# Last feed-forward: high and low activations side by side, one product of 512 columns for both

**Trace summary.** The page is one execution under the profiler, slowest core; times in us unless marked ns, Lnnn a source line. Parts: engine busy times, 40 slices in busy tenths (PEclk is TensorE's granted clock), DMA queues, the critical chain, the costliest instruction groups (busy, mean ns, idle before and its releaser), DMA issues.

```text
span 2474.9 us, 43865 instructions
## 1 busy us (share of the span) xinstructions
PE 2332.1 (94%) x18452; PEld 1975.0 (80%) x18452; DVE 1496.0 (60%) x2463; ACT 963.0 (39%) x1640; POOL 76.4 (3%) x148
## 2 busy tenths in 40 slices
PE   8999999999999988877879999999999999999998
PEld 6788789788888766667767888888888887778997
DVE  5647477655577667766545655566654444575654
ACT  2344136523222566442324523223423222455542
POOL 0000000000000000000000000000000000000000
PEclk9999999999999999898989999999999999999999
DMA  8324535344456211000003344445343444213653
GB/s 307 111 85 171 200 107 185 111 139 153 145 184 207 105 52 35 1 4 21 4 3 136 128 145 137 152 171 171 128 152 131 151 153 165 76 35 126 219 187 134
DMA packets 55923, 311.04 MB, mean 126 GB/s; under 512 B 5936, under 2 KB 9392, under 8 KB 28080
## 3 DMA queue, kind: packets, MB, share of 16 engines
q1 hardware_dynamic: 32944, 224.75, 26.2%
q0 software_dynamic: 20736, 75.51, 9.2%
q10 hardware_dynamic: 2048, 7.98, 0.8%
HBM read 307.16 MB, written 1.05 MB: 125 GB/s over the span
## 4 chain that ended last, share of the span: by engine, by line
PE 82%; DVE 10%; ACT 4%; issue 3%; DVEq 0%; DMA 0%; SPq 0%; ACTq 0%
PE bank L1680 16%; PE bank L1683 16%; PE bank L1687 16%; PE bank L1525 7%; PE bank L1522 2%; PE bank L1775 2%; PE bank L1493 1%; PE bank L1500 1%; PE bank L1496 1%; PE bank L1310 1%; PE bank L1317 1%; PE bank L1313 1%; PE bank L1386 1%; PE bank L1621 1%; PE bank L1380 1%
## 5 line engine op out<-in xcount | busy, mean ns | idle before, releaser
L2858 DVE TENSOR_TENSOR w_lo<-ring,w_hi 128x1024 fp32r<-128x1024 f32 (+1 forms) x195 | 232.2, 1192 | 375.1 <-ACT w_hi L2262 375.1
L1680 PE MATMUL bank<-ffn_x_hi,w_hi 128*128 128x512 f32 x984 | 383.0, 389 | 0.0
L1683 PE MATMUL bank<-ffn_x_lo,w_hi 128*128 128x512 f32 x984 | 382.8, 389 | 0.0
L1687 PE MATMUL bank<-ffn_x_hi,w_lo 128*128 128x512 f32 x984 | 382.8, 389 | 0.0
L2262 ACT ACTIVATE w_hi<-ring 128x1024 fp32r<-128x1024 f32 (+1 forms) x195 | 200.2, 1028 | 261.3 <-PE bank L1683 230.3
L2762 DVE SCALAR_TENSOR_TENSOR ms<-mod_rows,c_silu 128x1024 f32<-128x1024 f32 x216 | 263.5, 1220 | 1.9
L1680 PEld LDWEIGHTS bank<-ffn_x_hi,w_hi 128*128 128x128 f32 x984 | 184.7, 188 | 38.8 <-DVE w_lo L2858 0.6
L1687 PEld LDWEIGHTS bank<-ffn_x_hi,w_lo 128*128 128x128 f32 x984 | 184.7, 188 | 38.6
L1683 PEld LDWEIGHTS bank<-ffn_x_lo,w_hi 128*128 128x128 f32 x984 | 184.7, 188 | 38.0
L1680 PE MATMUL bank<-ffn_h_hi,w_hi 128*128 128x512 f32 x484 | 189.1, 391 | 0.0
L1687 PE MATMUL bank<-ffn_h_hi,w_lo 128*128 128x512 f32 x484 | 188.3, 389 | 0.0
(11 more groups left out here) (544 smaller groups left out, 5162.8 us busy)
## 6 DMA issues: line engine op xcount, KB each, us to landing
ring<-in_stream SPq DMA_DIRECT2D x211, 1024.0 KB, 4.9
mod_rows<-in_mod_stream POOLq DMA_DIRECT2D x144, 512.0 KB, 3.9
one_const<-in_one ACTq DMA_DIRECT2D x1, 1665.0 KB, 15.0
mix_const<-in_two ACTq DMA_DIRECT2D x1, 1440.0 KB, 6.7
win_const<-in_win ACTq DMA_DIRECT2D x1, 1216.0 KB, 5.2
x<-in_x SPq DMA_DIRECT2D x4, 256.0 KB, 4.7
c_silu<-in_c SPq DMA_DIRECT2D x1, 1024.0 KB, 9.8
x<-in_x SPq DMA_DIRECT2D x1, 1024.0 KB, 25.0
```

The lines of the kernel that those rows point to most:

```text
L1680: mm = pe.matmul(bank[:, 0:tok], w_high, hi, start=k == 0, stop=False)
L1683: mm = pe.matmul(bank[:, 0:tok], w_high, lo, start=False, stop=False)
L1687: mm = pe.matmul(bank[:, 0:tok], w_low, hi, start=False, stop=last)
L2858: V.tensor_tensor(low[:, 0:h.nk, :], raw_half(h), high[:, 0:h.nk, :].bitcast(F32), ALU.subtract).then_inc(sem("w_split"), 1)
```

**Starting point.**

| | before |
|---|---|
| time, median of 3 (lowest to highest) | 2477.74 us (2472.57 to 2481.58) |
| the profiled execution: time, span | 2476.65 us, 2474.9 us |
| granted TensorE clock over the span | 0.974 |
| PE busy | 2332.1 us (94%) |
| DVE busy | 1496.0 us (60%) |
| ACT busy | 963.0 us (39%) |
| chain that ended last | PE 82%, DVE 10%, ACT 4%, issue 3% |

**Computes.**

```
def swiglu(h, w_in, w_out):
    gate, up = jnp.split(h @ w_in, 2, axis=-1)
    return (jax.nn.silu(gate) * up) @ w_out
...
        x = x + 0.5 * m_lat[:, 8] * swiglu(modulate(rms_norm_2(x), m_lat[:, 6], m_lat[:, 7]), ffn_in[l, 1], ffn_out[l, 1])
...
    return rms_norm_2(x, final_gain)
```

**Change tried.** The low part of an activation is written into columns 256 to 511 of the tensor whose columns 0 to 255 hold the high part. One matmul of 512 columns multiplies a high weight block by both, into both halves of a bank; the low weight block by the high activations goes to columns 0 to 255 as before. On the way out, ACT copies columns 256 to 511 of the bank to SBUF and DVE adds columns 0 to 255; Silu, the product and the hidden follow from the sum. In the down projection DVE adds the two halves of a bank to x by two operations. The split weights now lie in ffn_h_lo alone, high part and low part both.

```diff
@@ -622,8 +622,12 @@
 
         def last_half(n):
 
-            s = n % LAST_SPLITS
-            return [ph5[name][:, 4 * s:4 * s + 4, SEQ:TOK].rearrange("p c (k m) -> p c k m", m=P) for name in ("h_hi", "h_lo")]
+            at = 4 * (n % LAST_SPLITS)
+            return [ph5["h_lo"][:, k:k + 2, :].rearrange("p c (k m) -> p (c k) m", m=P) for k in (at, at + 2)]
+
+        def low_columns(name, kc):
+
+            return ph5[name + "_hi"][:, kc, SEQ:TOK]
 
         def scaled_of(which):
             return chunks_of["scaled"] if which == (1, 0) else hn
...
@@ -1586,20 +1586,83 @@
                 for c in range(ADDED, KC):
                     sum_squares(c, token_parts(SEQ, layer))
 
+            def last_ffn(tok):
+
+                halves = halves_of[3]
+                b_h, b_w = tally("hidden", FFC), tally("w_split", len(halves))
+                parts = [slice(0, tok)]
+
+                def enter(n):
+                    pe.wait_ge(sem("w_split"), b_w + n + 1)
+                    tile_no[0] = halves[n].tile + 1
+                    if halves[n].m == 1:
+                        release_tile()
+
+                def products(n, kc, bank, both, begins, ends):
+
+                    high, low = (t[:, kc, :] for t in last_half(n))
+                    mm = pe.matmul(bank[:, :], high, both, start=begins, stop=False, skip_group_check=True)
+                    if kc == 0:
+                        first(mm)
+                    mm = pe.matmul(bank[:, 0:tok], low, both[:, 0:tok], start=False, stop=ends, skip_group_check=True)
+                    if kc == 0 and n > 0:
+
+                        mm.then_inc(sem("w_used"), 1)
+                    return mm
+
+                taken = [take_bank() for _ in range(2)]
+                keep_busy(taken[0][0], WARM)
+                for kc in range(KC):
+                    wait_normed(kc)
+                    for n, (bank, full) in enumerate(taken):
+                        if kc == 0:
+                            enter(n)
+                        mm = products(n, kc, bank, ph5["x_hi"][:, kc, :], kc == 0, kc == KC - 1)
+                        if kc == KC - 1:
+                            mm.then_inc(full, 1)
+                for n, h in enumerate(halves):
+                    if n < 2:
+                        continue
+                    enter(n)
+                    if h.kind != "out":
+                        bank, full = take_bank()
+                        for kc in range(KC):
+                            mm = products(n, kc, bank, ph5["x_hi"][:, kc, :], kc == 0, kc == KC - 1)
+                        mm.then_inc(full, 1)
+                        continue
+                    if h.k0 == 0 and h.m == 0:
+                        pair = [take_bank() for _ in range(2)]
+                    bank, full = pair[h.m]
+                    summing = h.k0 + h.nk == FFC and h.m == 1
+                    if summing and h.c == 3:
+                        sum_squares(0, parts)
+                    if summing and h.c == KC - 1:
+                        sum_squares(ADDED, parts)
+                    for kc in range(h.nk):
+                        k = h.k0 + kc
+                        if summing and h.c == KC - 1 and kc == h.nk - 2:
+                            sum_squares(KC - 2, parts)
+                        if h.c == 0:
+                            pe.wait_ge(sem("hidden"), b_h + k + 1)
+                        mm = products(n, kc, bank, ph5["h_hi"][:, k, :], k == 0, k == FFC - 1)
+                    if k == FFC - 1:
+                        mm.then_inc(full, 1)
+                sum_squares(KC - 1, parts)
+
             def ffn(layer, which, tok):
 
-
+                if (layer, which) == (1, 1):
+                    return last_ffn(tok)
...
@@ -2267,7 +2330,7 @@
                 act.wait_ge(slot_loaded[h.tile % RING], 16 * (h.tile // RING + 1))
                 if n >= LAST_SPLITS:
                     act.wait_ge(sem("w_used"), used + n - LAST_SPLITS + 1)
-                nc.scalar.activation(last_half(n)[0][:, 0:h.nk // 2], raw_last(h), ACT.Copy).then_inc(sem("w_hi_ready"), 1)
+                nc.scalar.activation(last_half(n)[0][:, 0:h.nk, :], raw_half(h), ACT.Copy).then_inc(sem("w_hi_ready"), 1)
 
             def norm_stage(kind, which, tok, summed):
                 exp_and_ln()
@@ -2536,6 +2599,12 @@
             def ffn(layer, which, tok):
                 halves = halves_of[2 * layer + which]
                 b_g, b_p, b_u = tally("gate_ready", FFC), tally("product_ready", FFC), tally("w_used", len(halves) - 1)
+                two_columns = (layer, which) == (1, 1)
+
+                def copy_low(to):
+
+                    bank, _ = full_bank()
+                    nc.scalar.activation(to, bank[:, SEQ:TOK], ACT.Copy).then_inc(sem("low_copied"), 1)
                 other_table()
 
                 act.wait_ge(sem("normed"), tally.seen["normed"])
@@ -2556,13 +2625,21 @@
                         split_high(halves, EARLY + 1, b_u)
                     elif EARLY + 1 < n + 1 < len(halves):
                         split_high(halves, n + 1, b_u)
-                    if h.kind == "gate":
+                    if h.kind == "gate" and two_columns:
+                        copy_low(ffn_gate[:, h.c % 2, SEQ:TOK])
+                        act.wait_ge(sem("gate_summed"), h.c + 1)
+                        nc.scalar.activation(ffn_gate[:, h.c % 2, 0:tok], ffn_gate[:, h.c % 2, SEQ:TOK],
+                                             ACT.Silu).then_inc(sem("gate_ready"), 1)
+                    elif h.kind == "gate":
                         bank, free = full_bank()
                         nc.scalar.activation(ffn_gate[:, h.c % 2, 0:tok], bank[:, 0:tok], ACT.Silu).then_inc(sem("gate_ready"), 1)
                         act.wait_ge(sem("gate_ready"), b_g + h.c + 1)
                         act.nop().then_inc(free, 1)
                     elif h.kind == "up":
-                        turns.next()
+                        if two_columns:
+                            copy_low(ffn_hidden[:, h.c % 2, SEQ:TOK])
+                        else:
+                            turns.next()
                         act.wait_ge(sem("product_ready"), b_p + h.c + 1)
                         nc.scalar.activation(ph5["h_hi"][:, h.c, 0:tok], ffn_hidden[:, h.c % 2, 0:tok],
                                              ACT.Copy).then_inc(sem("hidden_hi"), 1)
@@ -2865,7 +2942,7 @@
                     split_base[0] = tally("w_hi_ready", len(halves))
                 dve.wait_ge(sem("w_hi_ready"), split_base[0] + n + 1)
                 high, low = last_half(n)
-                V.tensor_tensor(low[:, 0:h.nk // 2], raw_last(h), high[:, 0:h.nk // 2].bitcast(F32),
+                V.tensor_tensor(low[:, 0:h.nk, :], raw_half(h), high[:, 0:h.nk, :].bitcast(F32),
                                 ALU.subtract).then_inc(sem("w_split"), 1)
 
             def norm(kind, which, tok, summed=None):
@@ -2893,7 +2970,8 @@
                 def low_part(n):
                     kc, cols = chunks[n]
                     dve.wait_ge(sem("x_hi_ready"), b_hi + n + 1)
-                    V.tensor_tensor(to["x_lo"][:, kc, cols], scaled[:, kc, cols], to["x_hi"][:, kc, cols].bitcast(F32),
+                    low = low_columns("x", kc) if which == (1, 6) else to["x_lo"][:, kc, cols]
+                    V.tensor_tensor(low, scaled[:, kc, cols], to["x_hi"][:, kc, cols].bitcast(F32),
                                     ALU.subtract).then_inc(sem("normed"), 1)
 
                 for n, (kc, cols) in enumerate(chunks):
@@ -3350,10 +3428,18 @@
                 next_parts = token_parts(tok, (layer, which) != (1, 1))
                 ends = ends_by_tokens(layer, which)
                 b_g, b_p, b_h = tally("gate_ready", FFC), tally("product_ready", FFC), tally("hidden_hi", FFC)
+                two_columns = (layer, which) == (1, 1)
+
+                def add_columns(to, n):
+
+                    bank, free = full_bank()
+                    dve.wait_ge(sem("low_copied"), n + 1)
+                    link(V.tensor_tensor(to, to, bank[:, 0:SEQ], ALU.add))
+                    dve.nop().then_inc(free, 1)
 
                 def hidden_low(c):
                     dve.wait_ge(sem("hidden_hi"), b_h + c + 1)
-                    V.tensor_tensor(ph5["h_lo"][:, c, 0:tok], ffn_hidden[:, c % 2, 0:tok],
+                    V.tensor_tensor(low_columns("h", c) if two_columns else ph5["h_lo"][:, c, 0:tok], ffn_hidden[:, c % 2, 0:tok],
                                     ph5["h_hi"][:, c, 0:tok].bitcast(F32), ALU.subtract).then_inc(sem("hidden"), 1)
 
                 for n, h in enumerate(halves):
@@ -3374,8 +3460,16 @@
                         t = side.take()
                     if t is not None:
                         modulate(t, [2 * h.m, 2 * h.m + 1] if h.kind == "out" else [2 * (h.kind == "up") + h.m])
-                    if h.kind == "gate":
+                    if h.kind == "gate" and two_columns:
```

(33 more changed lines are left out.)

**After the run.** Run time went up by 1.4%.

| | before | after |
|---|---|---|
| time, median of 4 (lowest to highest) | 2475.86 us (2472.57 to 2481.58) | 2509.61 us (2507.04 to 2516.67) |
| the profiled execution: time, span | 2476.65 us, 2474.9 us | 2516.67 us, 2514.8 us |
| PE busy | 2332.1 us (94%) | 2346.6 us (93%) |
| DVE busy | 1496.0 us (60%) | 1517.2 us (60%) |
| ACT busy | 963.0 us (39%) | 974.1 us (39%) |

The ratio is 1.0141, 95% interval 1.0121 to 1.0161: 34.9 us slower on 2475.9 (30 to 40); the two medians lie 33.8 us apart.

A forecast was written before the change was run, and what follows sets the result against it. TensorE bounded the last feed-forward before; the change's ACT-DVE loop would set the pace. Groups 23 us, modulation sums 9 to 10, down projection minus 2, end 0.5: plus 30 on 2478, 2508 us, range 2495 to 2516.

The forecast's parts named there:

- The wide product saves 0.013 us a block: Last feed-forward: one wide product replaces two narrow ones, 0.013 us less for each of 528 weight blocks, about 7 us.
- The loop of high split, low split, add and Silu: Gate and up halves: these run in series across ACT and DVE; a gate half needs 2.99 us, an up half 3.44.
- A group takes 13.7 us: Two gate and two up halves: 13.5 us, about 13.7 with handoffs; about ten groups lose 2.2 to 2.3 each, 23 us.
- The modulation sums: Gate and up halves: eight sums stand in the loop too, about 1.2 us each, adding 9 to 10 us.
- The lead of the splits: Gate and up halves: gives little, since TensorE starts half n+3 as soon as step n splits it; no size given.
- The down projection saves 2 us: Down projection of the last feed-forward: free of the loop, so it saves 2 us.
- the end gains 0.5: End of the kernel: one more DVE operation adds 0.5 us.
- The way to the other side: Last feed-forward: overlap keeps TensorE fed, 2478 - 7 + 1 = 2472 us; chance of faster 0.06, same 0.04.

**Why the prediction was right.**

**The main cause.** A half is 128 output columns, and ACT and DVE split the weights of each into a high and a low part in advance. The change made Silu wait for DVE's add. In DVE's order that add stands behind the low split of the weights three halves ahead, which needs ACT's high split, and ACT's next high split stands behind Silu. So the two engines take turns, a group of four halves takes 14.07 us where TensorE needs 11.3, and TensorE waits for split weights though DVE is busy for little more than half of the time. With the order of the same operations changed (copy and add ahead of the splits) the kernel took 2471.09 us, ratio 0.9974 (0.9959 to 0.999), instead of 2509.61. With the kernel before left as it was, but Silu made to wait until DVE had drained, it took 2497.5 us, ratio 1.0099 (1.0073 to 1.0124).

**Slower, by 30 us.** Forecast 2508 us (2495 to 2516), measured 2509.61. The time came closer than the loss: 30 us were forecast on top of 2478, and 34.9 (30 to 40) measured on 2475.9, so a part of the closeness is luck. Point by point:

- *The wide product saves 0.013 us a block, 7 us in all, if nothing else bounds.* From start to start a wide product takes 0.227 us and a narrow one 0.120, not the 0.224 and 0.119 that the forecast took from counts, but the difference is right: 0.360 us a block before, 0.347 with the order changed so that TensorE bounds. That kernel came out 6.4 us faster than before (0.0026 x 2476; 2.5 to 10). The Trainium skill, "Perfetto Trace Analysis", Optimizing Tensor Performance, says that larger matmuls are more efficient than smaller ones. The trace agrees, with 3.7% of a block (0.013 of 0.360); in the gate and up halves of the changed kernel it doesn't help, since TensorE no longer sets the pace there.
- *The loop of high split, low split, add and Silu.* Shown, by opening it and by closing it in the other kernel.
- *A group takes 13.7 us.* It took 14.07, and this term was sized too small: the add was priced at 0.45 us, from the start of DVE's product to the start of its reader on ACT. It measured 0.60 us from the add to Silu (2376.24 to 2376.84) and 0.56 from an add to the product on DVE itself (2368.45 to 2369.01), since DVE waits for the add's own completion before it goes on or signals. Four of these are 0.5 us a group, and 13.5 + 0.5 is the 14.0 seen, where the forecast had added 0.2 for handoffs. The kernel before needed 11.52 us a group (32 x 0.360), so ten groups lose 25.5 us and not 23.
- *The modulation sums (DVE's sums of mod_rows by c_silu), 9 to 10 us.* Two sums lengthened a group from 14.07 to 16.62 us, so eight cost 10.2. With the sums put behind the add the four groups together took 9.9 us less and the kernel 2502.27 us. In the kernel before they had cost nothing: TensorE ran through them without a gap.
- *The lead of the splits, which run three halves ahead, gives little.* Ten groups and eight sums make 35.7 us, and the gate and up halves, from their first matmul to the first of the down projection, took 35.4 us longer (165.13 against 129.72). Little is left for a lead.
- *The down projection saves 2 us, the end gains 0.5.* The first did not come about in the changed kernel. Its down projection took 1.1 us longer than before (65.22 against 64.09): TensorE still waited 1.8 us for low splits at its start, and a block took 0.353 us. In the reordered kernel it took 61.88 us, 2.2 less than before. From the last matmul of the down projection to the last sum of squares it was 1.95 us against 1.36, 0.6 more. The three parts make 37.1 us for the two profiled executions, of which the one after is the slowest of its four; all runs together say 34.9 (30 to 40).
- *The way to the other side: copies, adds and splits overlap better than their order suggests.* They do not in this order. With copy and add put ahead of the splits they do, and that kernel's 2471.09 us is near the 2472 us forecast for this case.

The Trainium skill, "TensorE: Matmul & The Clock Gate", Architectural detail, states that ScalarE and VectorE take their instructions strictly in order. The trace agrees for DVE: ACT had written the high part of a hidden half by 2369.89 us (2369.47 and 0.42), DVE stood idle until its low split at 2370.87, and only behind that, at 2372.01, took the low part of the same half, which had been written for 2.1 us.

**The clock is not the cause.** The changed kernel showed a mean granted clock of 0.95 and 0.98 of 2.4 GHz in the stretches with TensorE's gaps, where it was 1.00 before. With the modulation sums moved behind the add, the gate and up halves had a clock of 1.00 and still had groups of 14.08 us, and the kernel before with Silu waiting for a drain lost 21.8 us in them at 1.00. What the lower clock would cost in a stretch that TensorE bounds was not tried.

**What to carry to other kernels.**

When an operation is moved from one engine to two, write down the order of each engine and follow one item through both; if the thread passes through an engine's unrelated work (here the splitting of later weights) and comes back, its length is the new pace, however idle each engine looks. Put what another engine waits for ahead of work done in advance, and put work that nobody waits for behind it. An order that left enough room before (ACT alone took the gate halves) may leave none once a wait is added.

**What the runs showed of the hardware.**

- A nop of DVE signalled while the 1.23 us operation ahead of it was still running. In the kernel before, with Silu made to wait for such a nop, Silu started at 2364.45 when that operation had started at 2363.88 and the next one in line, also ahead of the nop, started at 2365.02. With a drain in its place the kernel was slower by 24.5 us instead of 10.4. The Trainium skill, "Perfetto Trace Analysis", Sequencer Loop, says that the sequencer pushes an engine instruction into a queue and goes on to read the next; the trace agrees.
- Waiting on DVE for an operation's own completion costs about 0.2 us: a product that waited for an add's completion started 0.56 us after the add, where independent operations of the same size follow each other at 0.33 us (2372.01 to 2372.34).
- From start to start, a matmul of 512 columns with its weight load took 0.227 us (1960 to 1990 in the kernel before) and one of 256 columns 0.120 us, both at a granted clock of 1.00, so halving the columns leaves about 0.013 us of cost for each matmul (2 x 0.120 - 0.227).
- The pace of a fed TensorE differed between executions at the same granted clock of 1.00: a wide and a narrow matmul together took 0.347 us in the execution with copy and add put first and 0.353 us in the changed kernel's down projection. What sets it is not known.
